# Moving the loads of each expert's third weight matrix from SyncE's DMA queue to ScalarE's

### What does this kernel compute?

```python
def expert_block(args):
    e, toks, gs = args
    xb = x2[toks]
    hb = jax.nn.silu(xb @ w1[e]) * (xb @ w3[e])
    return (hb @ w2[e]) * gs[:, None]
...
routed = jax.ops.segment_sum(yb.reshape(n_rows, -1), row_t, num_segments=t)
shared = (jax.nn.silu(x2 @ ws1) * (x2 @ ws3)) @ ws2
return routed + shared
```

### Which lines change?

The helper that issues a load now takes the engine as an argument. For experts 3 and later of the first round (and all of later rounds) SyncE issues only w1 and w3. ScalarE issues both pieces of w2 of expert b+1 as the first thing of step b, after a wait on the tail count that frees the slot.

```diff
+    def expert_matrix(eng, l, n, u, slot, piece):
...
+        eng.dma_start(raw_slot(slot)[:, cols].rearrange("p (e n) -> p e n", e=1),
+                      src[:, :, cols]).then_inc(s_w[l][slot], 16)
...
                     for n in range(1, 8):
-                        for u in range(3):
+                        for u in (range(3) if n < 3 else range(2)):
                             one(Step(base, 4 + n, n), u)
...
                     for r in range(8):
-                        for u in range(3):
+                        for u in range(2):
                             one(Step(base + q, 4 + r, 8 * q + r), u)
...
-            def body(b, valid):
+            def body(b, valid, first):
+                if valid(1) and not (first and b.before(2)):
+                    n = b.after(1)
+                    slot, _ = weight_unit(n, 2)
+                    act.wait_ge(s["tail"], n.times(3 * PIECES, PIECES * (2 - 14)))
+                    for piece in range(PIECES):
+                        expert_matrix(act, l, n.expert, 2, slot, piece)
                 if valid(-2):
...
-            run_rounds(act, l, lambda rnd: run_steps(act, rnd, body))
+            run_rounds(act, l, lambda rnd: run_steps(act, rnd, lambda b, valid: body(b, valid, isinstance(rnd, int))))
```

More of the change, by code:

```diff
@@ L398, in weight_unit @@
         return k % SLOTS, 4 * b.q + k // SLOTS + 1
+    def expert_matrix(eng, l, n, u, slot, piece):
+        if u < 2:
+            w = i["expert_w1" if u == 0 else "expert_w3"]
+        else:
+            w = i["expert_w2"]
+        src = w[l].rearrange("e (p a) f -> p e (a f)", p=P)[:, bass.ds(n, 1), :]
+        cols = slice(piece * PIECE, (piece + 1) * PIECE)
+        eng.dma_start(raw_slot(slot)[:, cols].rearrange("p (e n) -> p e n", e=1),
+                      src[:, :, cols]).then_inc(s_w[l][slot], 16)
     block = ctx.enter_context(nc.Block())
@@ L411, in bc @@
             return v.partition_broadcast(P)
[L413 to L421, removed]
         def shared_matrix(l, u):
@@ L455, in one @@
                     sp.wait_ge(S[l]["tail"], b.times(3 * PIECES, PIECES * (u - 14) + piece - 1))
-                    expert_matrix(l, b.expert, u, slot, piece)
+                    expert_matrix(sp, l, b.expert, u, slot, piece)
             def one_round(rnd):
@@ L505, in _ @@
             for piece in range(PIECES):
-                expert_matrix(0, 0, u, 3 + u, piece)
+                expert_matrix(sp, 0, 0, u, 3 + u, piece)
         sp.wait_ge(s_norm, 1 * TILES)
@@ L539, in _ @@
         for piece in range(PIECES):
-            expert_matrix(1, 0, 0, 3, piece)
+            expert_matrix(sp, 1, 0, 0, 3, piece)
         sp.wait_ge(s_axT, 2 * TILES)
@@ L543, in _ @@
             for piece in range(PIECES):
-                expert_matrix(1, 0, u, 3 + u, piece)
+                expert_matrix(sp, 1, 0, u, 3 + u, piece)
         sp.wait_ge(s_norm, 3 * TILES)
```

### What does the profiler show before the change?

How to read it: one execution, slowest core, us unless ns; L and a number is a source line. 1 busy time by engine, 2 the same in 40 slices (tenths; PEclk the granted TensorE clock), 3 DMA queues, 4 the chain that set the end, 5 groups by cost and what they waited for, 6 DMA issues and landing times. The chain is left out here.

```text
span 1811.9 us, 25799 instructions
## 1 busy us (share of the span) xinstructions
PE 1598.8 (88%) x7836; PEld 1176.7 (65%) x7836; DVE 1400.7 (77%) x1944; ACT 1191.7 (66%) x1552; POOL 521.5 (29%) x505
## 2 busy tenths in 40 slices
PE   7779999999999999949799886999999998999991
PEld 7657766666666666638688775676666665666661
DVE  5858888888888888855657575889888887888883
ACT  4228878787888787730334442788888787877770
POOL 1642333323233233110000055233333232233212
PEclk9689999999999999969779987999999999999996
DMA  6578999999999999860210246899999999999973
GB/s 243 179 218 282 364 359 366 370 364 363 357 351 368 347 366 353 313 210 7 77 52 1 94 147 212 281 366 366 373 366 372 361 359 351 354 363 355 351 253 110
DMA packets 154833, 514.03 MB, mean 284 GB/s; under 512 B 28960, under 2 KB 30560, under 8 KB 154720
## 3 DMA queue, kind: packets, MB, share of 16 engines
q1 hardware_dynamic: 121728, 437.42, 64.8%
q0 software_dynamic: 33024, 75.63, 17.1%
HBM read 485.60 MB, written 61.47 MB: 302 GB/s over the span
## 5 line engine op out<-in xcount | busy, mean ns | idle before, releaser
L978 DVE TENSOR_TENSOR split<-raw,split 128x1024 fp32r<-128x1024 f32 x780 | 920.1, 1220 | 76.8 <-ACT split L697 72.0
L1387 PE MATMUL psum<-split,xT 128*96 128x512 f32 (+1 forms) x3696 | 912.0, 403 | 15.9 <-DVE xn L1012 4.4
L697 ACT ACTIVATE split<-raw 128x1024 fp32r<-128x1024 f32 x780 | 785.9, 1054 | 134.0 <-DMA raw<-in_expert_w 123.8
L1387 PEld LDWEIGHTS psum<-split,xT 128*96 128x96 f32 (+1 forms) x3696 | 619.9, 171 | 259.3 <-DVE split L978 16.5
L657 POOL DMA_INDIRECT sums<-xn,work x128 | 186.4, 1456 | 813.6 <-ACT xn L824 481.7
L1387 PE MATMUL psum<-split,hT 128*96 128x512 f32 (+1 forms) x1584 | 388.6, 394 | 6.2 <-DVE hT L999 4.0
L1387 PEld LDWEIGHTS psum<-split,hT 128*96 128x96 f32 (+1 forms) x1584 | 257.7, 163 | 114.5 <-DVE hT L999 4.5
L989 DVE TENSOR_TENSOR xT<-psum,xT 128x384 fp32r<-128x384 f32 (+1 forms) x280 | 146.3, 564 | 84.6 <-ACT xT L702 84.3
L824 ACT ACTIVATE xn<-psum,work 96x1024 f32<-96x1024 f32 x128 | 142.0, 1109 | 101.3 <-PE psum L1387 100.8
L702 ACT ACTIVATE xT<-psum 128x768 fp32r<-128x768 f32 (+1 forms) x140 | 115.7, 826 | 102.0 <-PE psum L1393 97.4
L627 POOL COPY work<-work 96x1 int32 (+1 forms) x128 | 124.7, 974 | 0.2
(11 more groups left out here) (141 smaller groups left out, 1032.5 us busy)
## 6 DMA issues: line engine op xcount, KB each, us to landing
raw<-in_expert_w SPq DMA_DIRECT2D x768, 512.0 KB, 12.1
raw<-in_shared_w SPq DMA_DIRECT2D x12, 512.0 KB, 12.0
raw<-in_attn_wqkv SPq DMA_DIRECT2D x8, 768.0 KB, 6.8
rows<-work POOLq DMA_DIRECT2D x8, 512.0 KB, 7.4
sums<-xn SPq DMA_DIRECT2D x8, 512.0 KB, 6.8
xn<-sums POOLq DMA_DIRECT2D x8, 512.0 KB, 7.5
raw<-in_attn_wo SPq DMA_DIRECT2D x8, 512.0 KB, 4.3
xn<-in_x SPq DMA_DIRECT2D x4, 512.0 KB, 10.2
```

Source lines behind the costliest of these rows:

```text
L697: act.activation(split_slot(slot)[:, 0, cols], raw_slot(slot)[:, cols], ACT.Copy).then_inc(S[l]["head"], 1)
L978: dve.tensor_tensor(w[:, 1, cols], raw_slot(slot)[:, cols], w[:, 0, cols].bitcast(F32), ALU.subtract).then_inc(S[l]["tail"], 1)
L1387: mm = pe.matmul(out_ap, stationary(a), moving(b), start=first and k == 0, stop=last and k == len(PASSES) - 1)
```

### How long did it take before?

| what | before |
|---|---|
| median of 3 runs | 1806.16 us |
| the profiled execution | 1813.72 us |
| its span | 1811.9 us |
| TensorE busy | 1598.8 us (88%) |
| VectorE busy | 1400.7 us (77%) |
| ScalarE busy | 1191.7 us (66%) |
| hardware DMA queue, packet time of 16 engines' span | 64.8% |
| software DMA queue (GpSimd's) | 17.1% |
| ScalarE idle before the head copies (L697), of it for `raw<-in_expert_w` | 134.0 us, 123.8 us |
| expert loads: count, size, median issue to landing | 768, 512 KB, 12.1 us |

### What was expected?

The prediction took the DMA engines to bound the expert stages, with the steady step unchanged and a small loss at layer ends: 1806 + 3 = 1809 us, 8 times in 10 between 1797 and 1830.

### What happened to the run time?

Run time went up by 1.6%.

| what | before | after |
|---|---|---|
| median of 3 runs | 1806.16 us | 1836.46 us (1831.07 to 1839.71) |
| ratio to before | 1 | 1.0156, 95% interval 1.0125 to 1.0188 |
| the profiled execution's span | 1811.9 us | 1834.7 us |
| DMA rate, 300 to 700 us | 361 GB/s | 352 GB/s |
| DMA share, 300 to 400 us | 1.04 | 1.03 |

The kernel became 1.6% slower. (The ratio is taken over all runs and is not the quotient of the two medians, 1.0168.) The numbers outside the expert stages hardly moved: where the first expert of layer 0 is written out, the changed kernel is 1.0 us ahead in the profiled execution. By the write-outs of experts 4 and 60 of a layer, the stretch between them took 571.5 us before and 582.6 us after in layer 0 (from 183.6 to 755.1, and from 182.6 to 765.2), and 570.6 against 580.8 us in layer 1. Those two stretches hold 21.3 of the 22.8 us between the spans.

What follows compares the result with a forecast made beforehand.

Steps and rivals of the forecast that it cites:

- the DMA engines set the pace: Expert stages, 300 to 700 us: DMA engines moved 144.24 MB at 361 GB/s, their share at 1.04.
- one queue already fills them: Expert stages: with the weight queue alone in a microsecond, DMA share was still 1.02, at 410 GB/s.
- the change moves no byte away: Expert loads: a third of the weight traffic goes to a second queue; no bytes are saved.
- the steady step stays as it is: Expert stages: a step of 10.26 us, with six loads of 512 KB, should keep its length.
- The backlog: SyncE's queued loads, more than a step deep at a landing time of 14.1 us, keep the DMA engines fed.
- w2 is issued late: ScalarE comes to the w2 issue 4 to 5 us after VectorE frees the slot; w2 still has over 12 us.
- The issue cost: Two w2 issues per step on ScalarE should hide in about 1.9 us free and a 0.60 us wait.
- an issue of over 1 us: Rival on ScalarE: long issues delay heads, 0.3 us more per step, about 1845 us; slower by over 0.3% had chance 0.35.
- The loss at the end of each layer: Layer ends: w2 overtakes w1 and w3, wanted sooner, costing up to 2.9 us, twice at most 5.8 us, likely half.

### Why was the prediction wrong?

The forecast was 1809 us, within 1797 to 1830; the kernel took 1836.46 us.

**The step that failed.** The prediction reasoned: the DMA engines set the pace in the expert stages, one queue already fills them, the change moves no byte away, so the steady step stays as it is. The first three are right. The step did not stay: between the write-outs of experts 4 and 60 it grew by 0.19 us in the mean (21.3 us over 112 steps in the profiled executions). The conclusion took the time of a byte for fixed. The DMA share did stay (1.04 before, 1.03 after, from 300 to 400 us), but a share says how occupied the engines are, not what they deliver: the rate from 300 to 700 us fell from 361 to 352 GB/s. 4 KB of weights held an engine for 173.2 ns before and 177.5 ns after. The kernel loads 768 x 128 such packets over 16 engines: 98304 x 4.3 ns / 16 = 26 us, if all lose what these do. The spans of the two profiled executions differ by 22.8 us.

**The main cause** of the slower time is this: the weight loads cost the saturated DMA engines about 2.5% more per byte. Each of the two halves of the change brings that on when it stands without the other.

- *The second queue, beside gathers and scatters.* In a kernel of loads alone, with gathers and scatter-adds running, splitting the loads over two queues with at most 9 under way made the phases 1.8% longer in one run and 1.4% in another; without gathers and scatters it made 0.4%. With at most 6 under way, near the full kernel's 6.3, a packet took 1.2% longer. With ScalarE's issues in the full kernel moved forward to 0.9 us after the slot is free, it still took 1827.32 us, 1.0% over the kernel before, and 4 KB took 177.2 ns.
- *The late moment.* With one queue, and w2 issued about as late as in the change (4.3 us after its slot is free, against 3.3 us) and behind the next expert's w1, the full kernel took 1826.21 us, 0.8% over the kernel before, and 4 KB took 176.9 ns.

Whether the two add up is open. The two ratios add to 1.9%, against a measured 1.56% (1.25 to 1.88). But in the profiled executions each half alone lost nearly as much in the steady stretches (from the write-out of expert 4 to that of expert 60, both layers) as both together: 21.8 us with two queues and the early moment, 19.1 us with one queue and the late moment, 21.3 us with the full change; and 4 KB took 177 ns in all three. Nor do the packets of the changed kernel look like those of the loads alone: there the packets on ScalarE's queue were the long ones (183.1 and 180.2 against 173.7 and 173.9 ns), as they were in the full kernel with two queues and the early moment (187.2 against 170.1 ns from 300 to 700 us), while in the changed kernel those on SyncE's were (177.6 against 173.7 ns).

The Trainium skill, on the page "DMA: Bandwidth & Descriptors", section "Issuing engines are not separate DMA queues", says that DMAs started from several engines run on the same 16 DMA engines and interleave, and that this only saves issue time. The runs agree that nothing is gained; in the loads alone, beside gathers, there was also a loss of 1.4 to 1.8%.

**The backlog** was said to keep the engines fed. That held on the whole, but it became thinner: 7.3 loads under way on average before and 6.3 after. (The 14.1 us of landing time that the prediction used is a median; the mean is 12.4 us, still more than a step.) Part of it is that w2 is issued late, 3.3 us after its slot is free where the prediction had 4 to 5 us. Another part is that w2 on its own queue overtakes: it landed in 8.9 us where SyncE's loads took 11.3 us, and then occupied a slot without being loaded or used. The Trainium skill, on the page "DMA: Bandwidth & Descriptors", section "Queues, rings and completion order", says that each DMA engine takes turns between the queues that have work, a packet at a time; the trace of the loads alone agrees, with landings of 8.6 us on the queue with a third of the loads and 17.4 us on the other.

What the thinner backlog costs is small where it could be measured. A steady depth of 6 was as good as 9 in the loads alone (133.6 against 133.3 us), and 4 cost 2.9%. In the changed kernel dips explain little: 4 loads were under way in 5.4% of the time from 300 to 700 us, at 339 GB/s, and 3 in 1.1%, at 248 GB/s, which is worth about 2 of the 9 GB/s that were lost. In the kernel with one queue and the late moment 4 were under way in 11% of the time (1250 to 1650 us), at 299 GB/s against 352 to 382 GB/s with more; whether the depth or the gathers of the same moment made that rate is not shown. Nor were the packets of the changed kernel the longer the fewer loads were under way: 4 KB took 169 ns with 5 and 181 ns with 7. With the same number under way they were longer than before, 176 against 166 ns with 6 and 181 against 169 ns with 7. Why the packets lengthen when the order is late and only one queue is used stays open.

**The issue cost** was said to hide in ScalarE's free time, and an issue of over 1 us was named as the strongest way to a slower time. The first was right: two added issues of 0.5 us each per expert, without the traffic, gave a ratio of 1.0003 (0.9985 to 1.0020). So the rival that was named had the wrong mechanism. (Its sum is slightly off too: 0.3 us over 124 steps gives 1843, not 1845 us.)

**The loss at the end of each layer**, put at 3 us in all, did not show: in layer 0 the changed kernel is 10.0 us behind at expert 60 and 10.1 us at the last. In its place there is a pause at the start: the engines moved nothing from 135 to 140 us. With the w2 loads of experts 1 to 5 given back to SyncE, so that as much was moved by 160 us as before the change, the kernel took 1838.53 us, a ratio of 1.0138 against 1.0156 for the full change, with overlapping intervals. So the pause is a small part at most.

### What carries over to other kernels?

Where DMA engines are full, look at bytes per occupied time, queue by queue, and not at the share alone; a change of queue or order can lower it with the share unmoved. Don't split a saturated stream of loads over two queues for its own sake, above all not where gathers and scatters run beside it. In a ring of buffers, issue a load when its slot comes free, not at a convenient place in another engine's program. A load that overtakes the others on its own queue only holds its slot.

### What did the runs show of the hardware?

Two weight queues cost next to nothing while they ran alone (a 4 KB packet took 164.3 ns in the mean with one and 165.0 ns with two) and 2.5% per packet beside GpSimd's gathers and scatter-adds (172.0 to 173.0 against 176.4 to 177.3 ns with at most 9 under way), and 1.2% with at most 6. One queue ran as fast with 6 loads of 512 KB under way as with 9. An issue on ScalarE's sequencer took 0.34 us for a load of 512 KB and 0.50 us for one of 1 KB, and did not show in the time of the kernel.
